# One transformer layer on eight cores: first weight tile loaded in two parts, two transposes and a broadcast moved, a buffer of its own for the last weight chunk

## What was changed

It does five things, in three places of the program. The opening: tile 0 is loaded, and split by ACT and DVE, in two parts, the first for blocks 0 and 1 (256 columns), the second for blocks 2 to 7 (768 columns). Tile 1 comes one block later than before. The 4 KB of `gain` are issued by SP ahead of the first block of x_t, and no longer by ACT. Three small loads of POOL (`rel_small_in`) wait for block 1. `WARM_UP` goes from 28 to 16. Behind the opening: `spread_root` stands after four blocks of dt instead of two, and DVE does `keep_dt_rows` ahead of tile 1's convolution instead of behind it. Tile b 1 is turned after both tiles c 0 and c 1 instead of between them. At the end of mix: the high part of chunk 18's first half gets a place apart (`x_parts`, which is used next at the end of peer), so ACT doesn't wait for product 15 with it. DVE makes the rests in the order (17, first), (18, first), take(15), (17, second), (18, second), and PE does two blocks of product 17 ahead of `turn_mixed(1)` and two behind it, instead of four behind it.

```diff
-WARM_UP = 28
+WARM_UP = 16
+FIRST_BLOCKS = 2
...
-TURN_B = {2: 0, 3: 1, 5: 2, X_AT: 5}
+TURN_B = {2: 0, 4: 1, 5: 2, X_AT: 5}
...
+        def split_done(n):
+            return order(n) + 2
+        def raw_arrived(n):
+            return 16 * (n // RAW + 1) + (16 if n % RAW == REST_IN else 0)
+        REST_IN = RAW - 1
+        first_cols, other_cols = slice(0, FIRST_BLOCKS * P), slice(FIRST_BLOCKS * P, D)
...
+            def load_first(part):
+                cols = (first_cols, other_cols)[part]
+                sp.dma_start(w_raw[:, 0, cols], a["w_xbc"][0:P, cols]).then_inc(raw_in[(0, REST_IN)[part]], 16)
+            sp.dma_start(gain[:], a["norm_mix_g"]).then_inc(gain_in, 16)
             for k in range(KD):
...
                 if k < 2:
-                    load(k)
+                    load_first(k)
+                if k == 2:
+                    load(1)
...
         def gpsimd(pool):
+            pool.wait_ge(a_in[1], 16)
...
+                        if k == FIRST_BLOCKS:
+                            pe.wait_ge(high, split_done(0))
...
+                        if k == FIRST_BLOCKS:
+                            pe.wait_ge(low, split_done(0))
...
-                    if k == KD // 4:
+                    if k == KD // 2:
                         spread_root()
...
+            def split_first(part):
+                act.wait_ge(raw_in[(0, REST_IN)[part]], 16)
+                cols = (first_cols, other_cols)[part]
+                act.activation(w_hi[:, 0, cols], w_raw[:, 0, cols], ACT.Copy).then_inc(high, 1)
...
-                act.dma_start(gain[:], a["norm_mix_g"]).then_inc(gain_in, 16)
...
+            def split_first(part):
+                dve.wait_ge(high, part + 1)
+                cols = (first_cols, other_cols)[part]
+                dve.tensor_tensor(w_lo[:, 0, cols], w_raw[:, 0, cols], w_hi[:, 0, cols].bitcast(F32), ALU.subtract).then_inc(low, 1)
...
-                if n == 1:
+                if n == 0:
                     keep_dt_rows()
...
+        RESTS = [(c, half) for c in SPLITS[:-2] for half in range(2)] + [(c, half) for half in range(2) for c in SPLITS[-2:]]
...
+            if (c, half) == (LAST_CHUNK, 0):
+                return x_parts.rearrange("p s (k m) t -> p (s k) (m t)", m=HALF // P)
...
             output(16, first)
+            output(17, range(2))
             turn_mixed(1)
-            output(17, first)
+            output(17, range(2, KD // 2))
...
-            split(18)
+            split(18, (0,))
+            split(18, (1,))
...
             split(17, (0,))
             keep_rest(QK_ROUNDS + Y_ROUNDS)
+            split(18, (0,))
+            take(15)
             split(17, (1,))
-            take(15)
-            split(18, (0,))
             keep_rest(QK_ROUNDS + Y_ROUNDS + 1)
             split(18, (1,))
```

More of the change, by code:

```diff
@@ L316, in sync @@
                 else:
-                    sp.wait_ge(low, order(n - RAW) + 1)
+                    sp.wait_ge(low, split_done(n - RAW))
                 load(n)
@@ L408, in multiply_last @@
                 pe.wait_ge(evacuated, n - 1)
-                pe.wait_ge(low, order(n) + 1)
+                pe.wait_ge(low, split_done(n))
                 for k in range(KD):
```

27 lines of the change are left out of this document (16 added, 11 removed).

## The program it belongs to

```
h = rms_norm(x, norm_mix_g)
q, k, v, z, xbc, dt_raw, g_att, g_ssm = split(h @ w_in)
o_att = window_attention(q, k, v, ...) @ w_o_attn
o_ssm = ssd_mixer(z, xbc, dt_raw, ...) @ w_o_ssm        # conv over xbc, SiLU, chunked scan
mixed = sigmoid(g_att) * o_att + sigmoid(g_ssm) * o_ssm
x = x + mixed @ w_out
x = x + peer(rms_norm(x, norm_ffn_g), ...)              # 128 experts' rows gathered per token
x = x + (p @ w_ple) * sigmoid(rms_norm(x, norm_ple_g) @ w_ple_gate)
```

## Baseline

| | us |
|---|---|
| median of 3 runs (least, most) | 908.59 (906.57, 908.9) |
| the profiled execution's own time | 911.53 |
| its span on the slowest core, core 6 | 909.9 |
| least span of a core, core 3 | 902.2 |

### Its profile

The page is one execution under the profiler, slowest core; times in us unless marked ns, Lnnn a source line. Parts: engine busy times, 40 slices in busy tenths (PEclk is TensorE's granted clock), DMA queues, the critical chain, the costliest instruction groups (busy, mean ns, idle before and its releaser), DMA issues.

```text
span 909.9 us, 10162 instructions; the slowest of 8 cores (902.2 to 909.9 us)
## 1 busy us (share of the span) xinstructions
PE 768.6 (84%) x3078; PEld 506.4 (56%) x3078; DVE 570.5 (63%) x1016; ACT 292.6 (32%) x536; POOL 178.3 (20%) x176
## 2 busy tenths in 40 slices
PE   7999999999999999999990779577868677667777
PEld 6678888888888757657770335243424234223325
DVE  5577585675766637778945665555655565575454
ACT  6244341321313137677611121121212021322423
POOL 0307000000000000000012333334234333243330
PEclk9999999999999999999996869898888889788899
DMA  7713721111200599998999999999999999999991
GB/s 220 204 28 93 209 60 33 48 47 47 60 11 1 161 286 287 336 301 264 316 340 336 312 330 323 330 337 331 330 329 335 337 337 339 336 319 314 335 351 48
DMA packets 31990, 212.93 MB, mean 234 GB/s; under 512 B 4560, under 2 KB 6192, under 8 KB 12352
## 3 DMA queue, kind: packets, MB, share of 16 engines
q0 software_dynamic: 20096, 138.04, 45.9%
q1 hardware_dynamic: 11696, 74.23, 25.8%
q10 hardware_dynamic: 144, 0.00, 0.0%
HBM read 211.69 MB, written 0.57 MB: 233 GB/s over the span
## 4 chain that ended last, share of the span: by engine, by line
PE 52%; DMA 25%; DVE 9%; issue 7%; ACT 4%; POOL 2%; DVEq 0%; ACTq 0%; SPq 0%; POOLq 0%
DMA peer_rows<-in_peer_uv,peer_expert 24%; PE prefix_odd_banks L393 12%; PE banks L393 11%; PE peer_expert_acc L1789 9%; PE prefix_sums L549 3%; DVE peer_rows L1999 3%; PE banks L1111 2%; PE prefix_turn L511 2%; PE banks L1130 2%; PE banks L1132 2%; PE banks L1131 2%; POOL peer_rows L1680 2%; PE banks L424 2%; DVE split_input L1485 1%; DMA prefix_w_raw<-in_w_xbc 1%
## 5 line engine op out<-in xcount | busy, mean ns | idle before, releaser
L1789 PE MATMUL peer_expert_acc<-peer_rows,peer_diagonal 128*128 128x512 f32 x508 | 266.4, 684 | 122.3 <-ACT peer_diagonal L1869 122.3
L1789 PEld LDWEIGHTS peer_expert_acc<-peer_rows,peer_diagonal 128*128 128x128 f32 x508 | 108.8, 221 | 272.7 <-issue 272.7
L1680 POOL DMA_INDIRECT peer_rows<-in_peer_uv,peer_expert x126 | 142.1, 1128 | 491.9 <-DVE peer_expert L1939 234.4
L1999 DVE SCALAR_TENSOR_TENSOR peer_rows<-peer_rows,peer_h 128x1024 f32<-128x1024 f32 x128 | 155.0, 1225 | 121.9 <-DMA peer_rows<-in_peer_uv,peer_expert 119.3
L1864 ACT ACTIVATE peer_hidden<-peer_hidden 128x4 f32<-128x4 f32 (+1 forms) x41 | 8.4, 205 | 298.6 <-DVE peer_rows L1999 298.6
L393 PE MATMUL banks<-split_input,prefix_w_hi 128*128 128x512 f32 x320 | 89.1, 399 | 3.7 <-DVE split_input L734 1.7
L393 PE MATMUL prefix_odd_banks<-split_input,prefix_w_hi 128*128 128x512 f32 x320 | 90.3, 404 | 0.0
L780 DVE SCALAR_TENSOR_TENSOR prefix_conv<-prefix_padded,prefix_taps,prefix_conv 128x1024 f32<-128x1024 f32 x60 | 77.1, 1285 | 6.3
L393 PEld LDWEIGHTS banks<-split_input,prefix_w_hi 128*128 128x128 f32 x320 | 59.4, 189 | 18.9 <-issue 5.4
L393 PEld LDWEIGHTS prefix_odd_banks<-split_input,prefix_w_hi 128*128 128x128 f32 x320 | 60.2, 190 | 15.8 <-issue 2.0
L393 PE MATMUL banks<-split_input,prefix_w_lo 128*128 128x512 f32 x160 | 50.7, 398 | 0.1
(11 more groups left out here) (385 smaller groups left out, 1099.4 us busy)
## 6 DMA issues: line engine op xcount, KB each, us to landing
stream<-in_w_stream SPq DMA_DIRECT2D x19, 2048.0 KB, 15.4
prefix_w_raw<-in_w_xbc SPq DMA_DIRECT2D x24, 512.0 KB, 3.7
mix_fifth<-in_w_stream SPq DMA_DIRECT2D x4, 2048.0 KB, 11.3
prefix_staging<-in_x_t SPq DMA_DIRECT2D x8, 512.0 KB, 6.3
prefix_square<-scratch_sums POOLq DMA_DIRECT2D x4, 512.0 KB, 5.2
peer_rows<-in_w_stream SPq DMA_DIRECT2D x1, 2048.0 KB, 21.6
peer_rows<-in_peer_uv,peer_expert POOLq DMA_INDIRECT x126, 11.5
prefix_kv_apart<-in_w_stream SPq DMA_DIRECT2D x1, 1280.0 KB, 11.2
```

Of the source, the lines that this page charges most:

```text
L1680: pool.indirect_dma_start(rows[:, slot % RING, :], None, a["peer_uv"], bass.IndirectOffsetOnAxis(ap=expert[:, slot:slot + 1], axis=0)).the ...
L1789: mm = pe.matmul(expert_acc[:, half, :], diagonal[:, slot % DIAGONALS, :], rows[:, slot % RING, D + half * HALF:D + (half + 1) * HALF], st ...
L1999: dve.scalar_tensor_tensor(out=u, in0=u, scalar=1.0, in1=h[:], op0=ALU.mult, op1=ALU.mult, accum_out=hidden[:, slot:slot + 1]).then_inc(do ...
```

## Expected

PE was taken to bound the prefix, full DMA engines 425 to 880 us. Opening 0.9 + dt 1.6 + turn 0.3 + tail 0 = 2.8 us off 908.59 gave 905.8 us; own range 904.6 to 906.8, full 903.2 to 908.2.

## Timing with the edit

| | median | range | runs |
|---|---|---|---|
| before | 908.08 us | 905.92 to 908.90 | 6 |
| after | 903.58 us | 902.73 to 904.62 | 6 |

What follows compares the result with a forecast made beforehand.

Steps and rivals of the forecast that it cites:

- The opening, 0.9 us: Kernel start to the sum of squares: 0.75 us from earlier products, plus a bit of the clock's cost hidden in waits.
- from there the chain is the old one: Opening, after ACT starts tile 1 (14.8 us): 3.43 us to DVE's next h_lo and 1.43 to PE, as before.
- so I expect the fall again: Opening: PE's clock drops to 1.2 GHz again, some 8 matmuls at twice the time, 1.9 us.
- The end of 2.65 us: Opening's upper limit: the clock stays up, so 0.75 + 1.9 = 2.65 us are gained.
- The rival of a second fixed price: Opening: tile 0's second load part costs 2.0 us more, opening -1.1, total 907.8 us; within a case given 0.27.
- Dt and the spread root, 1.6: Behind the opening: two more dt blocks remove PE's 1.59 us wait for the root; tile 2 starts 1.6 us earlier.
- turn_dt, 0.3: Prefix: PE's 0.27 us wait for the dt rows goes, as they already lie ready; 0.3 us gained.
- The second b tile's turn: Prefix: turning it behind c 1 removes core 4's 1.22 us copy wait; with the dt-row wait 0 to 1.5, 0.3 taken.
- The tail, 0.8 at PE and 0 at the end: End of mix: PE gains 0.8 us, but none arrives because the DMA engines beside it are full.
- more arrives: Rival: the clock does not fall in the opening, or mix's tail gain comes through; 903.2 us at most, chance 0.18.
- The slow rival: Opening: shorter warm-up lets the low clock last into the dense stretch; 36 slow matmuls give 914.2 us; chance 0.07.
- The loss in the opening: Opening: later tile 1 and a clock fall on a core without one before, 1.15 us lost, 907.8 total; chance 0.27.

Runs made afterwards that it cites:

- dt_alone: The kernel before with only spread_root after four dt blocks instead of two and keep_dt_rows one tile earlier; ratio 0.9996 (0.9977 to 1.0015).
- turn_b_alone: The kernel before with only the second b tile turned behind both c products; ratio to before 0.9983 (0.9963 to 1.0003).
- tail_alone: The kernel before with only the edits at the end of mix; ratio to before 0.9988 (0.9967 to 1.0008).
- opening_alone: The kernel before with only the opening's edits (tile 0 split, tile 1 later, gain, small loads, warm-up); ratio to before 0.9985 (0.9967 to 1.0004).

## Review

### Why the prediction was right, and where it was not

**The opening, 0.9 us.** The total was near (1.0 in the first pair of traces, 1.25 over all), which is luck in part, as its working was wrong in both parts. The forecast had 0.75 us from the order and 0.15 from the clock; the runs show 0 to 0.4 and 0.9 to 1.25. The first part failed at "from there the chain is the old one": from tile 1's start to DVE's h_lo of the block that PE waits for it is now 4.14 us, not 3.43, because DVE is still at h_lo of block 2. Nor is it tile 1's load that sets its start, as reckoned, but ACT's list. The first products start 1.3 us earlier (10.32 to 9.02 us on the mean), not 2.5. The second part failed at "so I expect the fall again". In the first pair it did come again, on four of eight cores before and after, but after it cost time on two of them only; over all traces the spells are 25 of 40 and 14 of 56. The end of 2.65 us was reached on core 6 alone (39.19 to 36.57), where tile 1 came a microsecond earlier than reckoned. The Trainium skill, "TensorE: Matmul & The Clock Gate", section "HAM oscillation — how this bites in real kernels", tells of a kernel in which each wait for a load outlasts the work ahead of it and sends the clock down each time. The waits of the new opening, up to 1.4 us between the products and 2.8 us ahead of the first one on the cores without a spell at 1.2 GHz, left 42 of 56 cores without one, so this kernel is not such a case; dt_alone's wait of 2.63 us agrees with the page on six cores and not on two.

**The split load.** The rival of a second fixed price fell: tile 1 began 2.1 us later than before (12.19 and 14.30) for 0.5 MB more ahead of it, 1.92 us by the bytes, and on 52 of 56 cores ACT did not wait for its load even then. The price of 2.0 us was the estimate from the Trainium skill, "DMA: Bandwidth & Descriptors", section "Anatomy of one DMA — SWDGE (gpsimd) path". That page fits it to transfers that GpSimd issues; the loads here are issued by SyncE, and no trace here tests the page's figure.

**Dt and the spread root, 1.6, and turn_dt, 0.3.** Right in size: 1.9 together, on each core. (dt_alone gives 2.1; the new opening takes 0.2 of it back through the later root.) But the forecast took its arrival for certain ("all of it goes on"), and dt_alone shows that it hung on the turn edit. Without that the wait for the copy grows from 1.22 to 2.63 us, and the clock falls on six cores.

**The second b tile's turn, 0 on the slowest core beside the 0.3.** This is the step that failed most. "No wait takes its place on this core" is not so: 0.47 us does, on every core. And the c 0 product at 3.37 us was in the earlier trace rows neither named nor priced; it hid the 1.22 us that core 4 showed openly. In turn_b_alone the leg is 1.66 us shorter on six cores and no shorter on two; in the changed kernel, in which PE is earlier and the copy hardly, the leg gains 0.6.

**The tail, 0.8 at PE and 0 at the end.** At PE it is 1.05; the two waits became 0.95 us as foreseen ("about one"). At the end, the added work shows that only a part of what happens at this place arrives: 4.0 us there cost 3.0 us (2.1 to 4.0) less than 3.7 us in the prefix. The reading that PE is idle for a quarter of the time from 425 us on was too wide: it holds from 500 us, while from 425 to 470 us, where the tail lies, PE was idle for 3.6 of 45 us. tail_alone, -0.5 +-0.6 us, neither proves 0 nor excludes 1.05.

**The sum.** Ahead of the full stretch PE is 1.25 + 1.9 + 0.6 = 3.75 us earlier, against 2.8. The two measurements are 4.0 (3.0 to 5.0) and 2.9 (1.6 to 4.2), and 3.75 lies in both. The rival "more arrives", 903.2, which the median met, names the cause of the difference in part: the clock. Its premise that nothing but the waits sends the clock down does not hold at c 0 (last section). The slow rival is out: none of the 56 cores loses more than 1.5 us to the clock in the new opening. The loss in the opening came on two cores of the first pair of traces (cores 0 and 1, sum of squares 0.8 and 0.9 us later), the other six gained; on core 1 tile 1 came late, and the clock cost it nothing. DVE's wait of 1.95 us before tile b 3 is gone, as forecast; the product itself starts 5.1 us earlier on core 6 (67.22) instead of 2.8, since on this core the clock fell in the old opening and not in the new one, 2.6 us, and the leg behind the turn gives 0.6.

### What to carry to other kernels

A wait that is not in the profile may be hidden behind something slow; before pricing an edit that makes PE earlier, find the next thing that the engines must deliver and ask when it is ready, not whether PE waits for it today. Price a product by its length in the rows as well: one that takes 3.4 us where its twin takes 1.95 is a loss of the same kind as a gap. And in a kernel with a stretch full of transfers, ask where PE's time lies: ahead of the issue of these loads about its whole length arrived here, beside them little.

### What the runs showed of the hardware

The clock fell at c 0, near 66 us, on seven of eight cores of before, behind a stretch of some 15 us in which PE had no wait over 0.31 us; it fell there on four of eight in tail_alone, two in turn_b_alone, and none in the kernels with the new opening or with the dt edit. In opening_alone the instructions around c 0 are the same as before, and the turn ahead of it starts at 62.7 to 65.7 us instead of 62.8 to 66.2, half a microsecond earlier on the mean; no core falls. What decides is not shown by these runs. A wait of one length goes both ways: 2.63 us in dt_alone brought the clock down on six cores and left it up on two. Chips differ more than the change does: before took 908.1, 915.7, 917.4 and 920.4 us on the four chips of this study, so only ratios on one chip mean anything at this size.
